# Gates, merge input and memory product: one float32 matmul in place of three fp32r matmuls

## What was changed

Gates, merge input and memory product use one matmul of plain float32 weights (`w_raw`, not split) and plain float32 operands (`act_f`, the branch outputs themselves, `mem_f`). Their weight splits on ScalarE, VectorE and, for the late gates, GpSimd go, as do the splits of the merge operands and of the memory rows. ScalarE makes `act_f`, a copy scaled by the norm's gain, in the place of `act_hi`. The eight late gate tiles stay in SBUF (`room`, in the place of `act_lo`) instead of going through DRAM. Ring slots of unsplit units are freed by the end of their matmuls, not of their split. The output projection, the cross-attention's query and output, and the feed-forward layers keep three products.

```diff
+        act_hi_at = (nc.sbuf_base + 31) // 32 * 32
         act_hi = sb(stack, "act_hi", [P, KC, TOK], F32R)
         act_lo_at = (nc.sbuf_base + 31) // 32 * 32
         act_lo = sb(stack, "act_lo", [P, KC, TOK], F32R)
+        act_f = nc.alloc_sbuf_tensor_at("act_f", [P, KC, TOK], F32, offset=act_hi_at)
+        room = nc.alloc_sbuf_tensor_at("room", [P, KC, TOK], F32, offset=act_lo_at)
...
-        gate_dram = nc.dram_tensor("gate_scratch", [GATES, P, TOK], F32)
+        gate_dram = nc.dram_tensor("gate_scratch", [EARLY, P, TOK], F32)
...
+        def is_split(v):
+
+            u = v % U_END
+            return not (U_MG <= u < U_WO or U_XKV <= u < U_XQ)
+
+        SPLIT = [v for v in range(V_ALL) if is_split(v)]
+        split_at = {v: i for i, v in enumerate(SPLIT)}
+
...
             for v in range(lo, min(hi, V_ALL)):
                 if v >= RING:
-                    e.wait_ge(w_ready, v - RING + 1)
+                    if is_split(v - RING):
+                        e.wait_ge(w_ready, split_at[v - RING] + 1)
+                    else:
+                        e.wait_ge(unit_done, v - RING + 1)
                 for dst, src in unit_parts(v):
                     e.dma_start(dst, src).then_inc(raw_full[v % RING], 16)
...
+        def whole(e, v):
+
+            e.wait_ge(raw_full[v % RING], landed(v))
...
 
         def unit_pe(e, v, operand, k0=0, kn=KC, first=True, last=True, widths=(HALF, HALF), chunk=None):
 
-            e.wait_ge(w_ready, v + 1)
+            if is_split(v):
+                s = split_at[v]
+                e.wait_ge(w_ready, s + 1)
+                hi, lo = operand
+                parts = ((w_lo[:, s % 2], hi), (w_hi[:, s % 2], lo), (w_hi[:, s % 2], hi))
+            else:
+                whole(e, v)
+                parts = ((w_raw[:, v % RING], operand),)
             if first:
                 tile_free(e, v)
-            hi, lo = operand
             ts = tile_of(v) % 2
             for k in range(kn):
                 if chunk is not None:
                     chunk(e, k)
                 wk = slice(k * P, (k + 1) * P)
-                for n, (w, x) in enumerate(((w_lo, hi), (w_hi, lo), (w_hi, hi))):
+                for n, (w, x) in enumerate(parts):
                     at = 0
                     for h, wd in enumerate(widths):
-                        mm = e.matmul(pg[:, ts, h, 0:wd], w[:, v % 2, wk], x[:, k0 + k, at:at + wd],
-                                      start=first and k == 0 and n == 0, stop=last and k == kn - 1 and n == 2)
+                        mm = e.matmul(pg[:, ts, h, 0:wd], w[:, wk], x[:, k0 + k, at:at + wd],
+                                      start=first and k == 0 and n == 0, stop=last and k == kn - 1 and n == len(parts) - 1)
...
+                        for c in range(KC):
+                            e.activation(act_f[:, c, :], xT[:, c, :], ACT.Copy, scale=S["norm0"].gain(c))
...
-                                    if u + 6 <= NG + 3:
-                                        load_units(e, vg + u + 6, vg + u + 7)
+                                    load_units(e, vg + u + RING, vg + u + RING + 1)
...
                             if part == 0:
-                                e.wait_ge(w_ready, v + 1)
+                                whole(e, v)
                             if late == 0 and u:
                                 e.wait_ge(gate_read, 2 * u + h - 1)
                             for k in range(4 * late, 4 * late + 4):
-                                wk = slice(k * P, (k + 1) * P)
-                                for m, (w, x) in enumerate(((w_lo, act_hi), (w_hi, act_lo), (w_hi, act_hi))):
-                                    mm = e.matmul(pg[:, 1, h, 0:HALF], w[:, v % 2, wk], x[:, k, h * HALF:(h + 1) * HALF],
-                                                  start=k == 0 and m == 0, stop=k == KC - 1 and m == 2)
+                                mm = e.matmul(pg[:, 1, h, 0:HALF], w_raw[:, v % RING, k * P:(k + 1) * P], act_f[:, k, h * HALF:(h + 1) * HALF],
+                                              start=k == 0, stop=k == KC - 1)
                             if part == 1:
                                 mm.then_inc(gate_half, 1)
                             if part == 3:
...
-                        split_lo(e, vg + 1)
                         for n in range(NSTEP):
                             copy(n)
                             if n + 1 < NSTEP:
                                 read(n + 1)
                             gate_take(n)
-                            for j in finished(n):
-                                if j % 4 == 3:
-                                    split_lo(e, vg + j // 4 + 2) if j // 4 + 2 <= NG + 1 else None
                             if n + 1 < NSTEP:
...
-                                if h == 1 and u + 2 <= NG + 1:
-                                    split_hi(e, vg + u + 2)
                         exps(0)
-                        split_hi(e, vg + 1)
...
                 def late_slot(u):
-                    return w_raw[:, (vl + u) % RING, 0:TOK]
-
-                def spill_late(e, u):
-
-                    e.wait_ge(late_read, 2 * u + 2)
-                    e.dma_start(gate_dram.ap()[EARLY + u], late_slot(u)).then_inc(late_out[u % 2], 16)
-
-                def late_spilled(e, u):
-
-                    e.wait_ge(late_out[u % 2], 16 * (u // 2 + 1))
+                    return room[:, u, :]
...
                         for b in range(NB):
                             gather(e, b, 0)
-                            spill_late(e, b)
-                            if b:
-                                late_spilled(e, b - 1)
-                                load_units(e, vl + b + 3, vl + b + 4)
-                        late_spilled(e, NB - 1)
+                            load_units(e, vl + b + RING, vl + b + RING + 1)
...
-                        for u in range(LATE - 1):
-                            split_hi(e, vl + u + 2)
...
                         conv_taps(e, 0, PRE_TAPS)
-                        split_lo(e, vl + 2)
...
-                            if m % 2 == 0 and m // 2 + 3 <= LATE:
-                                split_lo(e, vl + m // 2 + 3)
...
-                    g = [G[:, m + KC * i, :] for i in range(3)]
+                    g = [G[:, m, :], G[:, KC + m, :], room[:, m, :]]
...
                 def out_pe(e, m):
                     v = v0 + U_OUT + m
-                    e.wait_ge(w_ready, v + 1)
+                    whole(e, v)
                     tile_free(e, v)
                     ts = tile_of(v) % 2
                     for k in range(KC):
-                        wk = slice(k * P, (k + 1) * P)
-                        if m == 0:
-                            e.wait_ge(op_lo, c0 + CONV_OUT + k + 1)
                         if k == 4 and m:
                             e.wait_ge(merged, m)
-                        first = k in (0, 4, 6)
-                        for n, (w, x) in enumerate(((w_lo, act_hi), (w_hi, act_lo), (w_hi, act_hi))):
-                            for h in range(2):
-                                out = pg[:, ts, h, 0:HALF] if k < 4 else pn[:, h, 0:HALF] if k < 6 else pa[h][:, 0:HALF]
-                                mm = e.matmul(out, w[:, v % 2, wk], x[:, k, h * HALF:(h + 1) * HALF],
-                                              start=first and n == 0, stop=k in (3, 5, 7) and n == 2)
+                        for h in range(2):
+                            out = pg[:, ts, h, 0:HALF] if k < 4 else pn[:, h, 0:HALF] if k < 6 else pa[h][:, 0:HALF]
+                            mm = e.matmul(out, w_raw[:, v % RING, k * P:(k + 1) * P], out_source(k)[:, h * HALF:(h + 1) * HALF],
+                                          start=k in (0, 4, 6), stop=k in (3, 5, 7))
                     mm.then_inc(unit_done, 1)
...
                         for m in range(KC):
-                            for i in range(3):
+                            for i in range(2):
                                 e.dma_start(G[:, m + KC * i, :], gate_dram.ap()[m + KC * i]).then_inc(g_in[m], 16)
-                            load_units(e, v0 + U_OUT + 3 + m, v0 + U_OUT + 4 + m)
-                        e.wait_ge(op_lo, c0 + CONV_OUT + KC)
+                        load_units(e, v0 + U_OUT + RING, v0 + U_WO + RING)
+                        e.wait_ge(unit_done, v0 + U_WO)
                         e.dma_start(mem_f[:].rearrange("p c m -> p (c m)"), mem_dram.ap()).then_inc(mem_in, 16)
-                        load_units(e, v0 + U_WO + 3, v0 + U_XO)
+                        load_units(e, v0 + U_WO + RING, v0 + U_XO)
...
-                        for c in range(KC):
-                            convert_hi(e, c0 + CONV_OUT + c, act_hi[:, c, :], out_source(c))
                         for m in range(KC):
-                            e.wait_ge(g_in[m], 48)
-                            e.activation(G[:, 2 * KC + m, :], G[:, 2 * KC + m, :], ACT.Tanh, scale=0.5).then_inc(g_tanh, 1)
```

(68 more changed lines are left out.)

## The computation

```python
# mixer_block(h, lp): h = rms_norm(x, g[0]), all float32
z = h @ lp['w_in']
q, kv, ng, a, c, mg = jnp.split(z, SPLITS, axis=-1)          # mg: 3 gates x 1024 columns
...
gm = jax.nn.sigmoid(mg.reshape(B, T, 3, D_MODEL))
merged = (gm[:, :, 0] * (o_nsa @ lp['w_nsa_out'])
          + gm[:, :, 1] * ((a_b * y_a) @ lp['w_a_out'])
          + gm[:, :, 2] * (y_c @ lp['w_c_out']))
return merged @ lp['w_o'], (kv_rows, win_all[:, -n_win:], st_a, st_c)

# reference, for each of DEPTH = 2 layers
mkv_p = (rms_norm(mem_prompt, mem_norm_g[l]) @ w_xkv[l]).reshape(n_seq_p, N_MEM, 2, X_HEADS, X_HEAD_DIM)
yp, stp = decoder_layer(yp, mkv_p, None, lp, rel_bias)       # 512 prompt tokens
ys, sts = decoder_layer(ys, cache_mem[l], past, lp, rel_bias)  # 8 sequences, one token each

# decoder_layer
x = x + rms_norm(mix, g[1])
x = x + rms_norm(cross_attention(rms_norm(x, g[2]), mem_kv, lp['w_xq'], lp['w_xo']), g[3])
x = x + rms_norm(swiglu(rms_norm(x, g[4]), lp['w_ffn_in'], lp['w_ffn_out']), g[5])
```

## The kernel as it stood

| | us |
|---|---|
| time, median of 3 runs | 3357.77 |
| lowest and highest run | 3352.01, 3369.47 |
| span of the profiled execution | 3360.0 |
| TensorE matmul busy | 2919.6 (87%) |
| VectorE busy | 1625.1 (48%) |
| ScalarE busy | 947.1 (28%) |
| GpSimd busy | 182.0 (5%) |

### One profiled run, no edit

The page is one execution under the profiler, slowest core; times in us unless marked ns, Lnnn a source line. Parts: engine busy times, 40 slices in busy tenths (PEclk is TensorE's granted clock), DMA queues, the critical chain, the costliest instruction groups (busy, mean ns, idle before and its releaser), DMA issues. The chain is left out here.

```text
span 3360.0 us, 51672 instructions
## 1 busy us (share of the span) xinstructions
PE 2919.6 (87%) x20048; PEld 2660.8 (79%) x20048; DVE 1625.1 (48%) x3350; ACT 947.1 (28%) x2039; POOL 182.0 (5%) x132
## 2 busy tenths in 40 slices
PE   5989997988797698999989899799887967799997
PEld 3977776877597697999988777678766967799997
DVE  4344556767464315554243455477674442445523
ACT  2123334630033123222222233365002321322221
POOL 1000000000002002000020000000000120200001
PEclk8978998997698767999989799899877976699998
DMA  5331115534252302333332211355243340123331
GB/s 158 103 114 54 57 45 172 181 112 103 54 176 69 126 23 62 92 95 89 95 83 80 101 54 62 97 182 180 74 101 109 110 144 13 51 73 91 93 93 55
DMA packets 491015, 321.50 MB, mean 96 GB/s; under 512 B 112214, under 2 KB 464796, under 8 KB 490244
## 3 DMA queue, kind: packets, MB, share of 16 engines
q1 hardware_dynamic: 456212, 310.32, 30.5%
q10 hardware_dynamic: 34560, 7.88, 1.1%
HBM read 294.63 MB, written 32.33 MB: 97 GB/s over the span
## 5 line engine op out<-in xcount | busy, mean ns | idle before, releaser
L281 DVE TENSOR_TENSOR w_lo<-w_raw,w_hi 128x1024 fp32r<-128x1024 f32 x296 | 368.6, 1246 | 502.4 <-ACT w_hi L274 502.3
L309 PE MATMUL pg<-act_hi,w_lo 128*128 128x260 f32 x2304 | 483.3, 292 | 72.1 <-DVE act_lo L400 46.5
L309 PE MATMUL pg<-act_hi,w_hi 128*128 128x260 f32 x2304 | 477.1, 290 | 0.0
L309 PE MATMUL pg<-act_lo,w_hi 128*128 128x260 f32 x2304 | 477.1, 290 | 0.0
L309 PEld LDWEIGHTS pg<-act_hi,w_lo 128*128 128x128 f32 x2304 | 367.5, 195 | 81.1 <-DVE w_lo L281 36.7
L274 ACT CAST w_hi<-w_raw 128x1024 fp32r<-128x1024 f32 x282 | 294.2, 1044 | 425.0 <-PE pg L309 349.3
L309 PEld LDWEIGHTS pg<-act_hi,w_hi 128*128 128x128 f32 x2304 | 369.0, 196 | 0.0
L309 PEld LDWEIGHTS pg<-act_lo,w_hi 128*128 128x128 f32 x2304 | 368.3, 196 | 0.0
L1344 DVE COPY pair<-pg 64x256 f32<-64x256 f32 x512 | 218.5, 427 | 112.2 <-PE pg L1444 62.9
L1444 PE MATMUL pg<-pair,w 128*128 128x256 f32 x1024 | 264.0, 380 | 0.0
L1344 ACT COPY pair<-pg 64x256 f32<-64x256 f32 x512 | 186.3, 364 | 172.2 <-PE pg L1426 97.1
(11 more groups left out here) (446 smaller groups left out, 5174.7 us busy)
## 6 DMA issues: line engine op xcount, KB each, us to landing
ring<-in_cache_kv SPq DMA_DIRECT2D x512, 128.0 KB, 2.3
w_raw<-in_w_ffn_in SPq DMA_DIRECT2D x88, 512.0 KB, 3.7
w_raw<-in_w_in SPq DMA_DIRECT2D x80, 512.0 KB, 3.7
cmem<-in_cache_mem SPq DMA_DIRECT2D x16, 1024.0 KB, 13.3
w_raw<-in_w_ffn_out SPq DMA_DIRECT2D x32, 512.0 KB, 4.0
G<-gate_scratch SPq DMA_DIRECT2D x48, 260.0 KB, 4.1
gate_scratch<-z SPq DMA_DIRECT2D x32, 260.0 KB, 2.0
win<-in_cache_win SPq DMA_DIRECT2D x16, 512.0 KB, 5.2
```

Source lines behind the costliest of these rows:

```text
L281: e.tensor_tensor(w_lo[:, v % 2, :], w_raw[:, v % RING, :], w_hi[:, v % 2, :].bitcast(F32), ALU.subtract).then_inc(w_ready, 1)
L309: mm = e.matmul(pg[:, ts, h, 0:wd], w[:, v % 2, wk], x[:, k0 + k, at:at + wd], start=first and k == 0 and n == 0, stop=last and k == kn - ...
```

## A guess before measuring

TensorE was taken to set the pace, busy in gates and merge input, waiting for VectorE's weight tails in the memory product. Terms -48, -7, +8, +9, +5 and -7 gave about -40 us: 3318 us, range 3270 to 3360.

## Timing with the edit

Run time went down by 2.6%.

| | before | after |
|---|---|---|
| time, median, us | 3361.72 | 3277.83 |
| lowest to highest, us | 3352.01 to 3369.47 | 3264.24 to 3278.49 |
| span of the profiled execution, us | 3360.0 | 3275.9 |
| TensorE matmul busy, us | 2919.6 (87%) | 2950.7 (90%) |
| VectorE busy, us | 1625.1 | 1512.3 |

The changed kernel is faster: the ratio is 0.9742, with a 95% interval of 0.9713 to 0.9772. TensorE is busy for 31 us more in a span that is 84 us shorter. The median of before has one run more here than in the page before, from which the forecast was made (3357.77 us).

The account below looks back on a forecast made before the run.

Parts of the forecast that it names:

- Price of a product: On TensorE, a float32 product takes about 0.43 us against 0.358 us in three parts, so each replaced product costs 0.075 us more.
- Memory product: Memory stretch, both layers: without weight tails queued on VectorE with the norm, units run through beside the norm; -48 us.
- Early gates: Early gates, both layers: +38 us of products, some 30 absorbed by present waits or paid by a shorter VectorE chain; +8 us.
- Clock: Whole kernel: a little gained from a steadier granted clock, -7 us.
- Merge input: Merge input, both layers: -26 us of operand and weight-tail waits, +19 us of dearer products; -7 us.
- Late gates: Late gates, both layers: +19 us of dearer products, less about 10 us for tails that leave VectorE; +9 us.
- The extra operand copy: ScalarE: an extra operand copy at an estimated 0.7 us a chunk, +5 us if half of it shows.
- The strongest way to the other side: Norm chain holds the memory stretch: all 86 us added are exposed, about 40 us of waits go; 3404 us; slower given 0.12.

## Afterwards

### Why the prediction was right, and where a term was not

The direction and the range held: 3318 us was forecast, with 3270 to 3360, and the kernel took 3277.8 us. The gain of 84 us was twice the 40 us that were summed up, and the time lies only 8 us inside the range. The early gates alone came out 51 us better than forecast. The other misses nearly cancel (late gates 21 us better; merge input 13 us and the part from the cross-attention on 13 us worse), and that is luck.

The main cause of the 84 us is that weight splits (ScalarE rounds a weight tile, VectorE makes the remainder) left the queues of these two engines, where they had stood between instructions that TensorE waited for; it is not the number of matmuls. Put back into the changed kernel, on data that stands in SBUF and that no product reads, the splits cost 47 us in the early gates (3325.3 us), and in the memory product, with TensorE waiting for them, 48 us more than without that wait (3327.4 against 3279.2 us). By stages, these two places give 93 us between them, 43 and 50, and the other stages together cost about 9.

- **Price of a product (0.43 us for float32, 0.075 us more than three parts): right.** In the changed kernel a product of 260 columns takes 0.44 us. With the early gates (the sixteen gate units of a layer that run beside the prompt's attention) in three parts again, but without any splits, the kernel took 3244.5 us; the float32 products of the early gates alone thus cost 33 us, where the forecast had 38. The plain float32 matmul is no gain in itself.
- **Memory product (-48 us): right, and for the reason given,** that TensorE waited for remainders which stood in VectorE's queue with the norm. The stage lost 50 us. (Of the 23.0 us of waits that the forecast put here, 21.9 lay in this product.) With the splits put back in both queues, on standing data, the stage grew by 11 us in both layers together, but the kernel stayed at 3279.2 us. With one more wait, TensorE's for each remainder, it took 3327.4 us. The remainders' own time hardly counted in the whole; what cost was a ring in which TensorE waited for VectorE's remainder, VectorE for a rounded chunk from ScalarE, and ScalarE for TensorE's last unit. The prediction named only VectorE's queue of this ring.
- **Early gates (+8 us): the step that failed; the stage lost 43 us.** The forecast took the present waits for a gap that would swallow some 30 of the added 38 us of work, and gave little to the shorter VectorE chain. But the waits went because their cause went. In the kernel before, VectorE stood still for ScalarE's cast 15 times in the first layer's early gates, 35.8 us in all, right before it normalised the softmax that TensorE needed next, and TensorE waited for that softmax 15 times, 20.4 us in all. With the splits back in the queues on standing data, the changed kernel took 3325.3 us; with the same work but without VectorE waiting for ScalarE, 3270.7 us, no slower than without splits. Over both layers the stretches of the gates lost 75 us when the splits were left out, and the float32 products took 32 us of that back.
- **Clock (-7 us): mis-sized.** With the same 1502 matmuls, the gates' stretch needed 241.5 us of TensorE's busy time in the first layer before (238.7 in the second) and 222.0 us (222.6) with the splits taken out, at a granted clock of 0.91 and 0.99 in the first: 20 and 16 us beside the 20 us of waits. They are part of what the early gates gained. In the kernel before, TensorE sat idle up to 2.4 us at a time there.
- **Merge input (-7 us): wrong in sign; from its first matmul on the stage took 6.5 us more.** The forecast took off 26 us of waits and added 19 us of products. The products cost 18 us, and the waits inside the stage, for weight remainders, went (5 us a layer). The rest of the 26 us stood ahead of the first matmul: there TensorE waited 7.9 us in the first layer for the split of an operand (`act_lo`), and 6.4 us are still spent until its sequencer has started the next block.
- **Late gates (+9 us): 11.7 us less,** 3 us of it in that wait ahead of the merge input. TensorE's waits for the softmax of the decode tokens on VectorE (`newq`, `stq`) fell from 15.6 to 11.0 us and from 4.1 us to nothing in the first layer. A remainder of 1.22 us stood ahead of that softmax in one of those places (at 835.71 us), but the longer products may also fill part of the waits, and the tiles' way through DRAM went with the same change; no run separates these.
- **The extra operand copy (+5 us): nothing.** From the norm's spread to the first score it is 13.4 us before and 13.3 after.
- **Not foreseen: from the cross-attention on, each layer takes 6 us more.** Its matmuls are unchanged, and the granted clock over the 200 us from its start is 0.66 in place of 0.69 in the first layer, 0.65 in place of 0.69 in the second. With splits back in the memory product's queues and TensorE not waiting for them, the second layer had 0.69 again and took 588.6 us from there on, as before (588.1). So the clock goes along with these 6 us; why it is lower was not tried.

The strongest way to the other side, that the norm chain and not the remainders holds the memory product's stretch, falls as well: with the same norm beside them, the eight units ran through in 31.0 us without a gap, where they had taken 58.2.

### What to carry to other kernels

Look at what stands between two links of a chain in an engine's queue: a short instruction that waits for another engine holds up everything behind it, and an engine that is 50% busy (VectorE in the early gates, 131 of 262 us) can still set the pace of a busy TensorE. Before paying for dearer matmuls to get rid of helper work, try the same helper work with its hand-over moved. Here that might have kept the cheaper products, which took 3244.5 us where the early gates' splits were left out altogether; no run made three-part products from real splits with the hand-over moved. And when waits of one or two microseconds on TensorE go, count the clock as well: in the first layer's early gates it was worth as much as the waits (19.6 us of busy time, 19.5 us of idle time).

### What the runs showed of the hardware

Short waits went along with a lower clock: in the early gates, idle times of at most 2.4 us, 20.4 us in a stretch of 262, came with a granted clock of 0.91, and the same matmuls without them had 0.99. In the memory product, idle times of 3.0 to 5.8 us between units came with 0.77 over its 58.2 us, and with 0.66 in the middle of it (1046 to 1066 us). The Trainium skill warns in "TensorE: Matmul & The Clock Gate", section "HAM oscillation — how this bites in real kernels", of a kernel whose waits (there for DMA) between bursts of matmuls throttle it each time; the memory product agrees with that, at 0.77 with waits and 1.00 without.

A remainder of 128x1024 on VectorE took 1.23 us in the early gates, and in the first layer's memory product of before 1.2 us in four cases and 2.30 us in three. Those three are the ones that began while an instruction of GpSimd for the norm was running, and each ended 1.1 us after that instruction did (the first: GpSimd until 1047.61 us, the remainder from 1046.38 to 1048.68). That reads like a wait for GpSimd within the instruction; no run tried it.
